# Compressed attention values as a block diagonal: one product for two query tiles

## The chip, the cores and the metric

The kernel runs on one core of a Trainium2 chip. Its time is the device time of one execution in microseconds (us), taken as the median of several runs. A core has five engines that run side by side and meet only through semaphores: TensorE (PE, with its weight loads listed apart as PEld), VectorE (DVE), ScalarE (ACT), GpSimd (POOL) and SyncE (SP), which here only issues transfers.

## What is computed

A decoder block: two attention mixers, a merge, then a mixture of experts. The change is in one branch of one mixer, the compressed branch of the sparse attention. Keys and values of 1024 tokens are compressed to 63 rows per key group (64 with a row of zeros), and each of the eight heads attends over them:

```python
def nsa_attention(...):
    kc = compress_blocks(tr(k_cmp), pe_k, w1_k, w2_k)      # 63 rows of 64
    vc = compress_blocks(tr(v_cmp), pe_v, w1_v, w2_v)
    ...
        dc = (t[:, None] - cmp_end[None, :]).astype(jnp.float32)
        lc = jnp.einsum('bghqd,bgnd->bghqn', qb, kc) * scale - slopes * dc
        pc = masked_softmax(lc, dc >= 0)
        oc = jnp.einsum('bghqn,bgnd->bghqd', pc, vc)
    ...
        return gb[..., 0:1] * oc + gb[..., 1:2] * osel + gb[..., 2:3] * ow
```

## The kernel before, in words

Both mixers run in one block of the program (`mixers`), as a list of units. A unit is one head, one tile of 128 query tokens and one branch. Heads go in eight pairs: pairs 0 to 3 are the forgetting attention, pairs 4 to 7 the sparse attention, h is 0 or 1 within a pair. The compressed branch (CMP) is different from the others: it is one unit per head for all eight tiles together, since 8 tiles by 64 compressed rows fill the same 512 columns that one tile of another branch does. It is the first unit of each head, so there are eight of them.

Every engine walks the same list by an order that is written out by hand. TensorE does, for the unit n in turn: `scores(n + 2)`, then `turn(n)` (transposes of the probabilities, L761), then `weigh(n - 1)` (probabilities times values, L786, or L777 for CMP). VectorE adds the bias to the scores (`add_bias`, L1090 or L1084 to L1087), ScalarE takes the exponential (`exps`, L936 or L932) and copies transposed probabilities out of PSUM (L881, tile `at_PT`), GpSimd does the small vectors of the softmax, and VectorE at last scales the weighed values into `at_y` (`combine`, L1133 for CMP). When a pair is finished, its `at_y` is transposed too (`turn_y`, L796) and copied out by ScalarE (L881) and VectorE (L1147); that falls just ahead of the `weigh` of the next pair's first unit, so the CMP unit of h = 0 has `turn_y` ahead of it in pairs 4 to 7 and the one of h = 1 has not.

In the CMP unit a transpose turns 128 columns, which are two tiles of 64 compressed rows: the first tile's probabilities come to lie on partitions 0 to 63 of `at_PT`, the second's on 64 to 127. The values `cmp_v` hold the same 64 rows twice, on both halves of the partitions. `weigh` then multiplies tile by tile, eight products of 64 rows by 64 columns: first the four of the lower half, then, after a wait for these to be complete (`half_weighed`), the four of the upper half. So that the two halves of one transpose don't write the same PSUM bank, the scores are laid out in another order than the tiles' own (`slot` in L740), and the table of distances and the gates are read in that order too. All of these are fp32, and each fp32 product of the program stands in the trace as two loads of weights and two products.

Of the kernel before, what the change touches and what calls it, by code (L numbers as in the profile page):

```python
# [18 lines left out]
ALU = mybir.AluOpType  # L19
# [7 lines left out]
P = 128  # L27
# [525 lines left out]
class Mixers:  # L553


    def __init__(self, nc, ctx, plan, w, room, gates, early):
        sb, ps, sem = allocator(nc, ctx)
        self.plan, self.w, self.gates, self.early = plan, w, gates, early
        self.S = [ps(f"at_S{s}", [P, S]) for s in range(2)]
        self.T = [ps(f"at_T{s}", [P, 512]) for s in range(2)]  # L560
        self.O = [ps(f"at_O{s}", [P, 512]) for s in range(2)]
        self.X = [sb(f"at_X{s}", [P, S]) for s in range(RING)]
        self.PT = [sb(f"at_PT{s}", [P, S]) for s in range(2)]
        self.y, self.yT = sb("at_y", [P, NT, P]), sb("at_yT", [P, S])
        self.q = [sb(f"at_q{h}", [P, S], F32R) for h in range(2)]
        self.k_hi = [sb(f"at_kh{h}", [P, S], F32R) for h in range(2)]
        self.k_lo = [sb(f"at_kl{h}", [P, S], F32R) for h in range(2)]
        self.v = [sb(f"at_v{s}", [P, NT * 2, HD]) for s in range(2)]
        self.low, self.rsum, self.rmax, self.inv, self.fac = (
            sb(f"at_{n}", [P, RING]) for n in ("low", "rsum", "rmax", "inv", "fac"))  # L570
        self.c_low, self.c_rsum, self.c_rmax, self.c_inv, self.c_fac = (
            sb(f"at_c_{n}", [P, NT]) for n in ("low", "rsum", "rmax", "inv", "fac"))
        self.kc, self.vc = sb("cmp_kc", [P, 2 * HD], F32R), sb("cmp_v", [P, HD])
        self.mask_f, self.mask = sb("fox_mask_f", [P, P]), sb("fox_mask", [P, P], F32R)
        self.W_WIN = WINDOW + P
        self.X_SEL, self.X_WIN, self.X_CMP = 0, S, S + self.W_WIN
        W_TAB = self.W_TAB = S + self.W_WIN + NT * HD
        self.dist = room[:, 0:W_TAB]
        self.bias = room[:, W_TAB:3 * W_TAB].rearrange("p (h n) -> p h n", h=2)
        self.decay = room[:, W_TAB:W_TAB + 2 * S].rearrange("p (h n) -> p h n", h=2)  # L580
        self.kvc = room[:, 3 * W_TAB:3 * W_TAB + S]
        rest = room[:, 3 * W_TAB + S:]
        self.hid, self.cube, self.act_out = (rest[:, n * HD:n * HD + N_CMP] for n in range(3))
        self.hidT = rest[:, 3 * HD:4 * HD]
        (self.scored, self.read, self.probs, self.guarded, self.inverted, self.gated, self.turned, self.weighed,
         self.combined, self.w_hi_done, self.w_lo_done, self.projected, self.y_stored, self.masked, self.made,
         self.decayed, self.blanked, self.tables, self.cmp_pe, self.cmp_act, self.cmp_dve, self.step,
         self.half_weighed) = (
            sem(f"at_{n}") for n in ("scored", "read", "probs", "guarded", "inverted", "gated", "turned", "weighed",
                                     "combined", "w_hi_done", "w_lo_done", "projected", "y_stored", "masked", "made",  # L590
                                     "decayed", "blanked", "tables", "cmp_pe", "cmp_act", "cmp_dve", "step",
                                     "half_weighed"))
        self.out = {A: sem("at_out_a"), V: sem("at_out_d")}
        self.proj = {A: sem("at_proj_a"), V: sem("at_proj_d")}
        self.small = Small(self, early, sem)
# [29 lines left out]
def mixers_pe(pe, g, a, h_hi, h_lo):  # L625
# [97 lines left out]
    def scores(n):  # L723
        u = plan.units[n]
        q = next(item for item in plan.items if item.pair == u.pair and item.kind == "q")
        if n == plan.first[u.pair]:
            for who in (A, V):
                pe.wait_ge(a.proj[who], q.j * PIECES + 3)
            if u.pair >= 4 and u.pair % 2 == 0:
                pe.wait_ge(a.cmp_dve, (u.pair - 4) // 2 * C_DVE + C_DVE)  # L730
            if n == 0:
                pe.wait_ge(a.masked, 4)
        if n > 0 and u.h == 1 and plan.units[n - 1].h == 0:
            for who in (A, V):
                pe.wait_ge(a.proj[who], (q.j + 1) * PIECES)
        a.wait_for_s(pe, u.s)
        out = a.S[u.s % 2]
        if u.br == CMP:
            for i in range(NT):
                slot = i // 4 * 4 + i % 2 * 2 + i // 2 % 2  # L740
                last = pe.matmul(out[:, slot * P:(slot + 1) * P], a.q[u.h][:, i * P:(i + 1) * P], a.kc[:, :],
                                 start=True, stop=True)
            last.then_inc(a.scored, 1)
            return
        b = u.h if u.br == FOX else BRANCH[u.br] - 1
        tile = slice(u.i * P, (u.i + 1) * P)
        for lo, hi in u.chunks:
            keys = slice(u.k0 + lo, u.k0 + hi)
            pe.matmul(out[:, lo:hi], a.q[u.h][:, tile], a.k_hi[b][:, keys], start=True, stop=False)  # L749
            if u.br == FOX and hi == u.nk:  # L750
                pe.matmul(out[:, hi - P:hi], g.ident_r[:, :], a.mask[:, :], start=False, stop=False)
            last = pe.matmul(out[:, lo:hi], a.q[u.h][:, tile], a.k_lo[b][:, keys], start=False, stop=True)  # L752
        last.then_inc(a.scored, 1)
# [10 lines left out]
    def weigh(n):  # L764
# [6 lines left out]
                wait_for_chunk(pe, a, plan.c_of["v", u.pair, half])  # L771
        out, v = a.O[n % 2], a.values(u.pair)
        if u.br == CMP:
            for half, rows in enumerate((LOW, HIGH)):
                for b in range(NT // 2):
                    i = b // 2 * 4 + half * 2 + b % 2
                    last = pe.matmul(out[:, i * HD:(i + 1) * HD], a.PT[n % 2][rows, b * P:(b + 1) * P], a.vc[rows, :],  # L777
                                     start=True, stop=True)
                if half == 0:
                    last.then_inc(a.half_weighed, 1)  # L780
                    pe.wait_ge(a.half_weighed, (u.pair - 4) * 2 + u.h + 1)
            last.then_inc(a.weighed, 1)
            return
        b = u.h if u.br == FOX else BRANCH[u.br] - 1
# [39 lines left out]
def mixers_act(act, a):  # L824
# [77 lines left out]
    def compress_out(grp):  # L902
        act.wait_ge(a.cmp_pe, grp * C_PE + 2)
        kc, vc = a.O[0][LOW, 2 * P:2 * P + HD], a.O[0][LOW, 3 * P:3 * P + HD]
        act.activation(a.kc[LOW, 0:HD], kc, ACT.Copy).then_inc(a.cmp_act, 1)
        act.activation(a.kc[HIGH, 0:HD], kc, ACT.Copy).then_inc(a.cmp_act, 1)
        act.activation(a.vc[LOW, :], vc, ACT.Copy).then_inc(a.cmp_act, 1)
        act.activation(a.vc[HIGH, :], vc, ACT.Copy).then_inc(a.cmp_act, 1)

    def hook(pair):  # L910
        if pair == 4:
            act.wait_ge(a.made, 8)
            act.wait_ge(a.blanked, 1 + 16 * BLANK_ROWS // P)
        for item in plan.items_of(pair):
            if item.kind == "q" and pair >= 4:
# [265 lines left out]
def mixers_pool(pool, a):  # L1181
# [13 lines left out]
    def gate(n):  # L1195
        u = plan.units[n]
        pool.wait_ge(a.inverted, n + 1)
        wait(pool, a.combined, n - RING + 1)
        column = ((u.pair - 4) * 2 + u.h) * 3 + BRANCH[u.br]
        if u.br == CMP:  # L1200
            pool.tensor_tensor(a.c_fac[:, :].rearrange("p (J r c) -> p J c r", J=2, r=2),
                               a.c_inv[:, :].rearrange("p (J c r) -> p J c r", J=2, c=2),
                               a.gates[:, :, column].rearrange("p (J r c) -> p J c r", J=2, r=2), ALU.mult
                               ).then_inc(a.gated, 1)
        else:
            c = slice(n % RING, n % RING + 1)
            pool.tensor_tensor(a.fac[:, c], a.inv[:, c], a.gates[:, u.i, column:column + 1], ALU.mult).then_inc(a.gated, 1)
# [11 lines left out]
def mixers(nc, g, d, plan, w, early, h_hi, h_lo, gates, fsum_dram, yb_dram, ya_dram, spare_rows, room):  # L1219


    with ExitStack() as ctx:
# [62 lines left out]
        def _(pool):  # L1285
# [10 lines left out]
            pool.memset(a.mask_f[:, :], 0.0).then_inc(a.masked, 1)  # L1296
            pool.memset(zero, 0.0).then_inc(a.blanked, 1)
            pool.memset(a.hidT[:, :], 0.0).then_inc(a.made, 1)
            pool.wait_ge(a.masked, 1)

            pool.affine_select(out=a.mask_f[:, :], in_=a.mask_f[:, :], compare_op=ALU.is_ge, fill=2.0 ** 99, base=0,
                               pattern=[[-1, P]], channel_multiplier=1).then_inc(a.masked, 1)
            tab = dict(allow_small_or_imprecise_dtypes=True, channel_multiplier=1)
            dist, X_SEL, X_WIN, X_CMP, W_WIN = a.dist, a.X_SEL, a.X_WIN, a.X_CMP, a.W_WIN
            BLOCKS = [[4 * P, 2], [P, 2], [2 * P, 2], [-CMP_STRIDE, HD]]
            pool.iota(dist[:, X_SEL:X_SEL + S], pattern=[[-1, S]], base=S - P, **tab).then_inc(a.made, 1)
            pool.iota(dist[:, X_WIN:X_WIN + W_WIN], pattern=[[-1, W_WIN]], base=WINDOW, **tab).then_inc(a.made, 1)
            pool.iota(dist[:, X_CMP:], pattern=BLOCKS, base=1 - CMP_LEN, **tab).then_inc(a.made, 1)
            pool.wait_ge(a.made, 4)

            def keep(lo, hi, pattern, base, mult):
                pool.affine_select(out=dist[:, lo:hi], in_=dist[:, lo:hi], compare_op=ALU.is_ge, fill=BIG,
# [2 lines left out]
            keep(X_SEL, X_SEL + S, [[-1, S]], S - P, 1)  # L1315
            keep(X_WIN, X_WIN + W_WIN, [[-1, W_WIN]], WINDOW, 1)
            keep(X_CMP, a.W_TAB, BLOCKS, 1 - CMP_LEN, 1)
            pool.wait_ge(a.made, 6)
            keep(X_WIN, X_WIN + W_WIN, [[1, W_WIN]], -1, -1)
            mixers_pool(pool, a)  # L1320

# [1167 lines left out]
```

## Time and profile before

| | |
|---|---|
| median of 3 runs | 2028.72 us (2025.56 to 2031.43) |
| the profiled execution | 2029.31 us, span 2027.5 us |
| busy share of the span | PE 90%, PEld 72%, DVE 59%, ACT 50%, POOL 14% |
| the two mixers | about 77 to 807 us of the span |
| sparse attention, pairs 4 to 7 | about 424 to 807 us |
| the eight CMP products (L777) | first 437.2, last 776.9 us |
| mean granted TensorE clock | 0.949 of full speed |

The page says which engine is busy and how much; it does not say what a stage waits for. For that the instructions of a stage are read in order of time, each with the idle time of its engine ahead of it and what ended that.

### The profile page before, as it was taken

To read this page: it belongs to the slowest core of one execution; us is meant where nothing else is said; L and a number is where in the kernel's file an instruction comes from. 1 tells how busy PE (TensorE), PEld (TensorE's weight loads), DVE (VectorE), ACT (ScalarE), POOL (GpSimd) and SP (SyncE) were. 2 spreads that over 40 slices of the span, in tenths; PEclk is the share of its full clock that TensorE was granted. 3 is DMA by queue.
4 is the path that set the end of the run, shared out by engine and by line. 5 is a ranking of instruction groups with operands and counts; after the bars stand their busy time and mean duration, and the time that the engine had idled before them with its cause. 6 is when DMAs were issued, how large, how long until landed. Compare 5 with 4: busy or idle time off the path is not lost. (4 is left out here: it accounts for less than half of the span.)

```text
span 2027.5 us, 27768 instructions
## 1 busy us (share of the span) xinstructions
PE 1834.7 (90%) x9304; PEld 1459.4 (72%) x9304; DVE 1198.2 (59%) x1959; ACT 1006.7 (50%) x1365; POOL 288.6 (14%) x506
## 2 busy tenths in 40 slices
PE   5899999999999999799999999379999999999970
PEld 2588898889888988566666444268777877787750
DVE  1544554445643655356654322568888888888856
ACT  2443554446644665121111232058777777777744
POOL 0200000001110211000000011022222222222104
PEclk9899999989999989899999999579999999999985
DMA  6351201110100000756553611269999999999947
GB/s 252 53 198 43 63 30 45 32 32 1 32 11 22 12 12 12 218 155 155 145 143 78 239 62 52 93 237 391 400 398 398 398 400 398 398 398 399 388 156 249
DMA packets 239026, 364.94 MB, mean 180 GB/s; under 512 B 27331, under 2 KB 125643, under 8 KB 238932
## 3 DMA queue, kind: packets, MB, share of 16 engines
q1 hardware_dynamic: 225778, 315.52, 45.2%
q0 software_dynamic: 7200, 26.22, 3.5%
q10 hardware_dynamic: 5956, 22.03, 2.7%
q8 instruction: 51, 0.84, 0.2%
q14 instruction: 41, 0.34, 0.1%
HBM read 325.97 MB, written 37.78 MB: 179 GB/s over the span
## 5 line engine op out<-in xcount | busy, mean ns | idle before, releaser
L2266 DVE TENSOR_TENSOR w_lo<-room,w_hi 128x2048 fp32r<-128x2048 f32 x102 | 233.3, 2287 | 34.1 <-ACT w_hi L2164 34.1
L786 PE MATMUL at_O<-at_v,at_PT 128*128 128x64 f32 x1632 | 212.5, 277 | 0.2 <-ACT at_PT L881 0.2
L2164 ACT ACTIVATE w_hi<-room 128x2048 fp32r<-128x2048 f32 x102 | 195.2, 1913 | 26.4 <-DMA room<-in_w_exp_down_dram 21.0
L786 PEld LDWEIGHTS at_O<-at_v,at_PT 128*128 128x128 f32 x1632 | 206.8, 199 | 0.6 <-ACT at_PT L881 0.5
L2266 DVE TENSOR_TENSOR w_lo<-wup,w_hi 128x2048 fp32r<-128x2048 f32 x68 | 155.8, 2293 | 60.5 <-ACT w_hi L2164 60.5
L881 ACT ACTIVATE at_PT<-at_T 128x512 f32<-128x512 f32 (+3 forms) x230 | 111.1, 497 | 146.8 <-PE at_T L761 145.3
L2164 ACT ACTIVATE w_hi<-wup 128x2048 fp32r<-128x2048 f32 x68 | 130.2, 1918 | 106.1 <-DMA wup<-in_w_exp_up_dram 86.5
L1090 DVE CUSTOM_DVE_ANT_0 at_X<-at_S,room 128x128 f32<-128x128 f32 (+5 forms) x192 | 138.7, 723 | 45.5 <-PE at_S L752 44.0
L936 ACT ACTIVATE at_X<-at_X,at_low 128x128 f32<-128x128 f32 (+5 forms) x192 | 143.1, 745 | 13.3 <-DVE at_low L1090 12.1
L671 PE MATMUL at_S<-h_hi,mix_hi 128*128 128x512 f32 x352 | 139.5, 396 | 0.0
L761 PE MATMUL at_T<-ident,at_X 128*128 128x128 f32 x848 | 131.3, 279 | 6.7 <-DVE at_v L1036 2.9
L673 PE MATMUL at_S<-h_hi,mix_lo 128*128 128x512 f32 x352 | 137.3, 390 | 0.0
L672 PE MATMUL at_S<-h_lo,mix_hi 128*128 128x512 f32 x352 | 137.1, 389 | 0.0
L2080 PE MATMUL GP<-w_hi,xT_hi 128*128 128x512 f32 x272 | 111.0, 408 | 17.3 <-DVE xT_lo L2259 17.2
L1480 DVE SCALAR_TENSOR_TENSOR mod_ffn<-mg_wada,csilu,mod_ffn 128x128 f32 (+1 forms) x256 | 104.7, 409 | 35.9 <-DMA mg_wada<-in_w_ada_dram 25.9
L1426 PE MATMUL mg_ps<-h_hi,mix_hi 128*128 128x512 f32 x256 | 107.6, 420 | 13.9 <-DVE mix_lo L1468 9.3
L1571 PE MATMUL oM<-w_out_sb,mt 128*128 128x512 f32 x256 | 115.0, 609 | 3.2 <-DMA w_out_sb<-in_w_out_dram 2.5
L2111 PE MATMUL YP<-w_hi,aT_hi 128*128 128x512 f32 x272 | 109.7, 403 | 8.6 <-DVE aT_lo L2277 8.6
L2050 POOL COPY idx<-ids 128x1 uint32 x34 | 50.4, 1482 | 447.0 <-PE TX L2070 413.7
L749 PE MATMUL at_S<-at_kh,at_q 128*128 128x512 f32 (+3 forms) x288 | 113.2, 393 | 0.0
L761 PEld LDWEIGHTS at_T<-ident,at_X 128*128 128x128 f32 x848 | 99.0, 143 | 16.3 <-DVE at_v L1036 3.4
L2080 PE MATMUL UP<-w_hi,xT_hi 128*128 128x512 f32 x272 | 109.4, 402 | 0.0
(325 smaller groups left out, 3902.5 us busy)
## 6 DMA issues: line engine op xcount, KB each, us to landing
wup<-in_w_exp_up_dram SPq DMA_DIRECT2D x34, 2048.0 KB, 10.7
room<-in_w_exp_down_dram SPq DMA_DIRECT2D x34, 2048.0 KB, 11.2
wgate<-in_w_exp_gate_dram SPq DMA_DIRECT2D x17, 2048.0 KB, 11.6
room<-in_w_exp_gate_dram SPq DMA_DIRECT2D x17, 2048.0 KB, 11.6
expert_rows<-mod_ffn ACTq DMA_DIRECT2D x34, 512.0 KB, 6.2
mix_raw<-in_w_in_dram SPq DMA_DIRECT2D x32, 512.0 KB, 4.9
mg_wada<-in_w_ada_dram SPq DMA_DIRECT2D x32, 512.0 KB, 4.1
wada<-in_w_ada_dram SPq DMA_DIRECT2D x4, 2048.0 KB, 22.8
```

The source lines that it names most:

```text
L671: pe.matmul(out[:, cols], hi[:, k, :], h_hi[:, k, cols], start=(k == 0), stop=False)
L672: pe.matmul(out[:, cols], hi[:, k, :], h_lo[:, k, cols], start=False, stop=False)
L673: last = pe.matmul(out[:, cols], lo[:, k, :], h_hi[:, k, cols], start=False, stop=(k == ND - 1))
L749: pe.matmul(out[:, lo:hi], a.q[u.h][:, tile], a.k_hi[b][:, keys], start=True, stop=False)
L761: last = pe.transpose(a.T[c % 2][:, b - lo:b - lo + P], a.X[n % RING][:, b:b + P], g.ident[:, :])
L786: last = pe.matmul(out[:, 0:HD], a.PT[n % 2][:, off:off + P], v[:, 2 * ((u.k0 + off) // P) + b, :], start=(off == 0), stop=(off + P >= u.nk))
L936: act.activation(x, x, ACT.Exp, bias=a.low[:, c], scale=-1.0, accum_out=a.rsum[:, c]).then_inc(a.probs, 1)
L1090: dve.tensor_tensor_reduce(out=x, in0=a.S[u.s % 2][:, 0:u.nk], in1=a.bias_of(u), scale=1.0, scalar=3e38, op0=ALU.add, op1=ALU.min, accum_o ...
L1571: last = pe.matmul(M[s][:, cols], mt[s][:, k, :], w[:, k, cols], start=(k == 0), stop=(k == ND - 1))
L2080: pe.matmul(out, xT_hi[:, k, :], hi[:, cols], start=(k == 0), stop=False)
L2164: act.activation(w_hi[n][:, part], raw[:, part], ACT.Copy).then_inc(hi_done, 1)
L2266: dve.tensor_tensor(w_lo[n][:, part], raw[:, part], w_hi[n][:, part].bitcast(F32), ALU.subtract).then_inc(lo_done, 1)
```

## The change

`cmp_v` becomes 128 by 128: the 64 rows of values stand twice, as two blocks on the diagonal, and the rest is zero (cleared once by a new `memset` on GpSimd). One product of 128 rows by 128 columns then gives both tiles that a transpose turned, side by side. `weigh` has four products in place of eight, the wait between the halves goes with its semaphore, and scores, distances and gates are in the tiles' natural order.

```diff
-        self.kc, self.vc = sb("cmp_kc", [P, 2 * HD], F32R), sb("cmp_v", [P, HD])
+        self.kc, self.vc = sb("cmp_kc", [P, 2 * HD], F32R), sb("cmp_v", [P, 2 * HD])
...
             for i in range(NT):
-                slot = i // 4 * 4 + i % 2 * 2 + i // 2 % 2
-                last = pe.matmul(out[:, slot * P:(slot + 1) * P], a.q[u.h][:, i * P:(i + 1) * P], a.kc[:, :],
+                last = pe.matmul(out[:, i * P:(i + 1) * P], a.q[u.h][:, i * P:(i + 1) * P], a.kc[:, :],
                                  start=True, stop=True)
...
         if u.br == CMP:
-            for half, rows in enumerate((LOW, HIGH)):
-                for b in range(NT // 2):
-                    i = b // 2 * 4 + half * 2 + b % 2
-                    last = pe.matmul(out[:, i * HD:(i + 1) * HD], a.PT[n % 2][rows, b * P:(b + 1) * P], a.vc[rows, :],
-                                     start=True, stop=True)
-                if half == 0:
-                    last.then_inc(a.half_weighed, 1)
-                    pe.wait_ge(a.half_weighed, (u.pair - 4) * 2 + u.h + 1)
+            for b in range(0, NT * HD, P):
+                last = pe.matmul(out[:, b:b + P], a.PT[n % 2][:, b:b + P], a.vc[:, :], start=True, stop=True)
             last.then_inc(a.weighed, 1)
...
-        act.activation(a.vc[LOW, :], vc, ACT.Copy).then_inc(a.cmp_act, 1)
-        act.activation(a.vc[HIGH, :], vc, ACT.Copy).then_inc(a.cmp_act, 1)
+        act.activation(a.vc[LOW, LOW], vc, ACT.Copy).then_inc(a.cmp_act, 1)
+        act.activation(a.vc[HIGH, HIGH], vc, ACT.Copy).then_inc(a.cmp_act, 1)
...
-            pool.tensor_tensor(a.c_fac[:, :].rearrange("p (J r c) -> p J c r", J=2, r=2),
-                               a.c_inv[:, :].rearrange("p (J c r) -> p J c r", J=2, c=2),
-                               a.gates[:, :, column].rearrange("p (J r c) -> p J c r", J=2, r=2), ALU.mult
-                               ).then_inc(a.gated, 1)
+            pool.tensor_tensor(a.c_fac[:, :], a.c_inv[:, :], a.gates[:, :, column], ALU.mult).then_inc(a.gated, 1)
...
             pool.memset(a.hidT[:, :], 0.0).then_inc(a.made, 1)
+            pool.memset(a.vc[:, :], 0.0).then_inc(a.made, 1)
             pool.wait_ge(a.masked, 1)
...
-            BLOCKS = [[4 * P, 2], [P, 2], [2 * P, 2], [-CMP_STRIDE, HD]]
+            BLOCKS = [[P, NT], [-CMP_STRIDE, HD]]
```

TensorE around the CMP unit of h = 0 in pair 4, in the program before: transposes of a probability tile, of the finished pair's `at_y`, the eight products, then the next unit's scores and transposes.

```order
L761 MATMUL at_T<-ident,at_X 128x128 x2
L796 MATMUL at_T<-ident,at_y 128x128 [waits at_out_a,at_combined]
L796 MATMUL at_T<-ident,at_y 128x128 x3
L796 MATMUL at_T<-ident,at_y 128x128 [waits at_out_a]
L796 MATMUL at_T<-ident,at_y 128x128 x3
L777 MATMUL at_O<-cmp_v,at_PT 128x64 [waits at_out_a,at_out_d,at_combined]
L777 MATMUL at_O<-cmp_v,at_PT 128x64 x3
L777 MATMUL at_O<-cmp_v,at_PT 128x64 [waits at_half_weighed]
L777 MATMUL at_O<-cmp_v,at_PT 128x64 x3
L749 MATMUL at_S<-at_kh,at_q 128x128 [waits at_read]
```

The same place in the changed program, where L787 is the transpose of `at_y`, L772 the CMP product and L746 the scores.

```order
L758 MATMUL at_T<-ident,at_X 128x128 x2
L787 MATMUL at_T<-ident,at_y 128x128 [waits at_out_a,at_combined]
L787 MATMUL at_T<-ident,at_y 128x128 x3
L787 MATMUL at_T<-ident,at_y 128x128 [waits at_out_a]
L787 MATMUL at_T<-ident,at_y 128x128 x3
L772 MATMUL at_O<-cmp_v,at_PT 128x128 [waits at_out_a,at_out_d,at_combined]
L772 MATMUL at_O<-cmp_v,at_PT 128x128 x3
L746 MATMUL at_S<-at_kh,at_q 128x128 [waits at_read]
```

Nothing moved but the products themselves: eight of 64 columns became four of 128, and the wait on `at_half_weighed` is gone. On VectorE, ScalarE and SyncE no instruction is added, removed or moved.

## Rows read from the trace of the kernel before

**Rows 1.** A window: length, busy PE, PEld, DVE, ACT, POOL; PE clock, DMA.

```profile
500.00:600.00 100.00, 97.79 (x688) 88.89 (x687) 52.72 (x169) 57.69 (x124) 13.95 (x70) 1.00 0.08 20
```

**Rows 2.** Waits of PE from 430 to 780: total, times, longest.

```profile
PE at_T L796 <- ACT at_PT L881: 2.0, 4, 0.5
PE at_T L761 <- DVE at_yT L1147: 1.7, 3, 0.6
```

**Rows 3.** The line of the CMP products, L777: durations in ns; who waited.

```profile
L777 PE MATMUL at_O<-cmp_v,at_PT x128: 272/272/388, 437.2 to 777.0; 64*128 64x64 f32 x128
...
  DVE at_y L1133: 23.0, 8
```

**Rows 4.** Timeline at h = 1 of pair 4: start, length, engine, [idle before].

```profile
475.79 0.74 PEld L761 LDWEIGHTS at_T<-ident,at_X 128*128 128x128 f32 x7
...
476.70 0.96 PEld L777 LDWEIGHTS at_O<-cmp_v,at_PT 64*128 64x128 f32 x8 [0.17 <-issue]
...
477.70 0.20 ACT L936 ACTIVATION_READ_ACCUMULATOR at_X<-at_X,at_low 128x1 f32 x1
...
478.89 0.19 PEld L749 LDWEIGHTS at_S<-at_kh,at_q 128*128 128x128 f32 x1
...
479.14 0.53 PEld L761 LDWEIGHTS at_T<-ident,at_X 128*128 128x128 f32 x5
```

**Rows 5.** Timeline at h = 0 of pair 4.

```profile
436.15 0.86 PEld L796 LDWEIGHTS at_T<-ident,at_y 128*128 128x128 f32 x8 [0.72 <-issue]
...
437.17 0.96 PEld L777 LDWEIGHTS at_O<-cmp_v,at_PT 64*128 64x128 f32 x8 [0.17 <-issue]
...
438.33 0.96 PEld L777 LDWEIGHTS at_O<-cmp_v,at_PT 64*128 64x128 f32 x8 [0.20 <-PE at_O L777]
...
439.47 0.69 DVE L1133 TENSOR_TENSOR at_y<-at_O,at_c_fac 128x512 f32<-128x512 f32 x1 [4.18 <-PE at_O L777]
...
440.08 0.68 DVE L1147 COPY at_yT<-at_T 128x512 f32<-128x512 f32 x1
...
440.81 0.14 PEld L761 LDWEIGHTS at_T<-ident,at_X 128*128 128x128 f32 x1 [0.79 <-DVE at_yT L1147]
```

**Rows 6.** Timeline: loads of fp32 products of 64 columns behind transposes.

```profile
432.26 0.42 PEld L761 LDWEIGHTS at_T<-ident,at_X 128*128 128x128 f32 x4
...
432.65 1.86 PEld L786 LDWEIGHTS at_O<-at_v,at_PT 128*128 128x128 f32 x16
```

**Rows 7.** Timeline: fp32 products of 36 columns, in the routing.

```profile
1212.23 1.95 PE L1585 MATMUL oL<-w_router,h2T 128*128 128x36 f32 x16 [0.88 <-ACT h2T L1624]
```

**Rows 8.** Timeline in the merge: loads of fp32 products of 512 columns.

```profile
826.62 0.19 PEld L1434 LDWEIGHTS mg_ps<-mg_ya,w_o 128*128 128x128 f32 x1 [0.24 <-issue]
827.05 0.19 PEld L1434 LDWEIGHTS mg_ps<-mg_ya,w_o 128*128 128x128 f32 x1 [0.24 <-issue]
```

**Rows 9.** Windows from L777 of h = 0 to L777 of h = 1.

```profile
437.17:476.70 39.53, 38.92 (x275) 36.95 (x274) 24.31 (x78) 22.25 (x55) 6.22 (x32) 0.87 0.18 41
524.19:559.65 35.46, 34.61 (x275) 32.28 (x275) 24.53 (x80) 23.40 (x57) 6.23 (x32) 1.00 0.17 46
649.12:688.62 39.50, 38.89 (x275) 36.95 (x274) 24.02 (x78) 22.51 (x55) 6.22 (x32) 0.87 0.15 41
736.12:774.98 38.86, 38.80 (x275) 36.78 (x274) 24.73 (x80) 23.11 (x57) 6.22 (x32) 0.87 0.04 15
```

**Rows 10.** Windows at half clock, first and last of three.

```profile
441.14:451.38 10.24, 10.24 (x48) 10.05 (x47) 4.63 (x19) 5.21 (x17) 1.56 (x8) 0.50 0.44 106
...
738.07:748.31 10.24, 10.24 (x48) 9.73 (x48) 4.38 (x16) 3.25 (x11) 1.19 (x6) 0.50 0.13 52
```

**Rows 11.** Timeline at the start of the mixers.

```profile
82.46 0.21 POOL L1296 MEMSET fox_mask_f<- 128x128 f32 x1
...
85.01 4.08 DVE L1006 TENSOR_TENSOR mix_lo<-mix_raw,mix_hi 128x512 fp32r<-128x512 f32 x4
...
91.29 0.19 PEld L671 LDWEIGHTS at_S<-h_hi,mix_hi 128*128 128x128 f32 x1
```

More of the change, by code:

```diff
@@ L586, in __init__ @@
          self.combined, self.w_hi_done, self.w_lo_done, self.projected, self.y_stored, self.masked, self.made,
-         self.decayed, self.blanked, self.tables, self.cmp_pe, self.cmp_act, self.cmp_dve, self.step,
-         self.half_weighed) = (
+         self.decayed, self.blanked, self.tables, self.cmp_pe, self.cmp_act, self.cmp_dve, self.step) = (
             sem(f"at_{n}") for n in ("scored", "read", "probs", "guarded", "inverted", "gated", "turned", "weighed",
                                      "combined", "w_hi_done", "w_lo_done", "projected", "y_stored", "masked", "made",
-                                     "decayed", "blanked", "tables", "cmp_pe", "cmp_act", "cmp_dve", "step",
-                                     "half_weighed"))
+                                     "decayed", "blanked", "tables", "cmp_pe", "cmp_act", "cmp_dve", "step"))
         self.out = {A: sem("at_out_a"), V: sem("at_out_d")}
@@ L906, in compress_out @@
         act.activation(a.kc[HIGH, 0:HD], kc, ACT.Copy).then_inc(a.cmp_act, 1)
-        act.activation(a.vc[LOW, :], vc, ACT.Copy).then_inc(a.cmp_act, 1)
-        act.activation(a.vc[HIGH, :], vc, ACT.Copy).then_inc(a.cmp_act, 1)
+        act.activation(a.vc[LOW, LOW], vc, ACT.Copy).then_inc(a.cmp_act, 1)
+        act.activation(a.vc[HIGH, HIGH], vc, ACT.Copy).then_inc(a.cmp_act, 1)
     def hook(pair):
         if pair == 4:
-            act.wait_ge(a.made, 8)
+            act.wait_ge(a.made, 9)
             act.wait_ge(a.blanked, 1 + 16 * BLANK_ROWS // P)
@@ L1308, in _ @@
             pool.iota(dist[:, X_CMP:], pattern=BLOCKS, base=1 - CMP_LEN, **tab).then_inc(a.made, 1)
-            pool.wait_ge(a.made, 4)
+            pool.wait_ge(a.made, 5)
             def keep(lo, hi, pattern, base, mult):
@@ L1317, in _ @@
             keep(X_CMP, a.W_TAB, BLOCKS, 1 - CMP_LEN, 1)
-            pool.wait_ge(a.made, 6)
+            pool.wait_ge(a.made, 7)
             keep(X_WIN, X_WIN + W_WIN, [[1, W_WIN]], -1, -1)
```

## The prediction

> **What bounds the kernel now.** I read the page first, for the engines' shares, and then left it: the change touches eight places of the sparse attention, and what counts is what limits that stretch. The window there shows TensorE busy for 97.8 of 100 us at full clock, VectorE and ScalarE for little more than half [rows 1]. Next the list of TensorE's waits from 430 to 780 us: five rows, of which these are the two largest, none over 2.0 us in total, so under 10 us of 350 [rows 2]. So TensorE is the bound here, and what shortens its own row of instructions shortens the stage. No other engine hides it.
>
> Then the line of the CMP products. It has 128 products (eight units, eight products, two instructions each), and VectorE stands idle 23.0 us in eight waits for them, 2.9 us a time [rows 3]. Last the order of time around two of the eight, one of each kind: h = 1, where the products stand between transposes and scores [rows 4], and h = 0, where `turn_y` is ahead of them and VectorE's `combine` and copy of `at_yT` behind [rows 5]. There the reader is to see three pieces in each unit: an idle of 0.17 us ahead of the first load of 64 rows, two groups of eight loads, and 0.20 us between the groups, which is the wait for the lower half.
>
> All phases behind the mixers begin when their block ends, so I let a gain in it pass to the end in full.
>
> **Pace of a product.** The trace has no fp32 product of 128 columns that isn't a transpose, so its price is bounded. From below: products of 64 columns go at (1.86 − 0.19) / 15 = 0.111 us each, load to load [rows 6], and products of 36 columns at (1.95 − 0.27) / 15 = 0.112 us [rows 7], with 0.27 for the length of the last one as in [rows 3]. Fewer columns don't make it faster, so at these widths the load sets the pace, not the columns. From above: products of 512 columns come every 0.43 us, with 0.24 us idle between loads [rows 8]; there the columns set it, at 0.43 / 512 = 0.84 ns each. By that 128 columns need 0.107 us, just under the load's 0.111. I take 0.111; the ends are 0.111 and 0.43.
>
> The idle of 0.17 us I take as gone: where loads of 128 rows follow transposes of 128 rows there is none [rows 6], and after the change every load here has 128 rows. If it stays, the sum loses up to 4 × 0.17 = 0.7 us.
>
> **The four units of h = 1** [rows 4]. The last of seven transposes loads at 475.79 + 0.74 − 0.14 = 476.39, so the next load can come at 476.49 (transposes go at 0.10). Eight loads end at 476.49 + 8 × 0.111 = 477.38, where before the scores came at 478.89: 1.51 us on TensorE's row. The scores take 0.25 us up to the next transposes, as before (478.89 to 479.14), so these could start at 477.63. But they need ScalarE's exponential, whose last piece ends at 477.70 + 0.20 = 477.90. With 0.05 us from one engine to the next (440.08 + 0.68 to 440.81 in [rows 5]) they start at 477.95, not 479.14. The gain is 1.19 us, and a wait of some 0.3 us on ScalarE comes in its place. Four units: 4.8 us.
>
> **The four units of h = 0** [rows 5]. Here VectorE is on the path: `combine` (439.47) waits for the last product, the copy of `at_yT` stands behind it in VectorE's order, and TensorE's fifth transpose waits for that copy (440.81, idle 0.79). The next load after `turn_y` can come at 436.15 + 0.86 − 0.14 + 0.10 = 436.97, the eighth at 436.97 + 7 × 0.111 = 437.75. Before, the eighth load of the second group was at 438.33 + 0.96 − 0.19 = 439.10, and VectorE began 0.37 us later. So it begins at 438.12, 1.35 us sooner, and the copy and the transpose behind it move by the same. Four units: 5.4 us.
>
> **What costs nothing.** The new memset on GpSimd has the size of the one that took 0.21 us, and stands ahead of the mask on which VectorE's first splits wait; these end at 85.01 + 4.08 = 89.09, and TensorE takes up the projections that need them at 91.29 [rows 11]. That is 2.2 us of cover. Without it the cost would be 0.2 us, once. Scores, distances and gates in another order are the same instructions of the same shapes. ScalarE's two copies into `cmp_v` are the same too.
>
> The sum is 4.8 + 5.4 = 10.2 us. Against the profiled execution's own 2029.31 us (0.6 above the median of the runs shown, inside their spread of 5.9) this gives 2019.1.
>
> **The clock.** Three times in these pairs the granted clock goes from 2.4 to 1.2 GHz, for 10.24 us each [rows 10]. Each time it is 2 to 4 us behind the first CMP load of h = 0, in pairs 4, 6 and 7, and never behind one of h = 1. The price is in the trace: from the CMP products of h = 0 to those of h = 1 the same 275 products take 35.46 us in pair 5, without a fall, and 39.53, 39.50 and 38.86 in the others [rows 9]. So a fall costs 3.4 to 4.1 us, and I take 4.0. What TensorE does ahead of it is light: from the `turn_y` loads to the products that resume after the copy, 436.15 to 440.88, it has transposes, small products and two idles [rows 5]. The change takes 1.35 of these 4.7 us out. If the chance of a fall (three of four) goes with the length of the light stretch, 3 × 3.4 / 4.7 = 2.2 falls stay. That is an estimate from one execution and the weakest step here. I choose two: one fall less, 4.0 us. Forecast: 2019.1 − 4.0 = **2015.1 us**.
>
> **The rivals.**
> Falls otherwise: all three stay, 2019.1; two go, 2011.1; all go, 2007.1; one comes in pair 5 as well, 2023.1. For each of these speaks that the three runs before differ by up to 5.9 us, more than one fall, with the same instructions.
>
> Twice the columns, twice the pace: load and product don't overlap in these short fp32 products, and each costs 0.111 + 0.107 = 0.218 us. At h = 1 the scores come at 476.49 + 8 × 0.218 = 478.23, the transposes at 478.48, a gain of 0.66; at h = 0 the eighth load is 7 × 0.107 = 0.75 later, a gain of 0.60. Together 5.0 us, 2024.3, about no change. Against it: at 512 columns the loads do lie under the products [rows 8].
>
> A page's rule comes to the same end: the Trainium skill, "TensorE: Matmul & The Clock Gate", section "Back-to-back issue gap", gives N / 2.4 ns and a small constant from one product to the next, so that eight products of twice the width take what sixteen took, and only the idles between them go. The trace doesn't agree at this width, where 36 and 64 columns have one pace [rows 6, 7].
>
> Slower: a product of 128 columns costs as much as one of 512, 0.43 us. At h = 1 that is 476.49 + 8 × 0.43 + 0.25 = 480.18, 1.04 later than before; at h = 0 7 × 0.32 − 1.35 = 0.9 later. Four of each: 7.7 us, 2037.0. It decides from 0.30 us a product, where 476.49 + 8 × 0.30 + 0.25 reaches 479.14. What speaks for it is only that no such product is in the trace.
>
> It doesn't do what it says: the gain of each unit comes back as a wait on ScalarE's or VectorE's next piece, 2029. The 0.3 us above is such a wait; a larger one isn't to be seen, since both are idle nearly half the time [rows 1].
>
> **How the numbers follow.** One or two falls fewer 0.42, the same three 0.26, none left 0.10, one more 0.06, no overlap 0.08, gain hidden 0.04, slower 0.04. About 0.3%, 6 us, is what a measurement of this kernel can tell from no change. Faster by more (under 2023): the first three and half of the fourth, 0.81. Within: the other half, no overlap and hidden, 0.15. Slower 0.04. The range goes from no fall left, 2007, to no overlap, 2024, and leaves out about 0.16; at a given number of falls the sum itself is good to about 1.5 us.
>
> **What would show it.** In the profile of the changed kernel: 64 CMP products in place of 128, load to load at 0.111, no idle ahead of the first load and none between groups; VectorE's eight waits for them down from 23.0 to about 12 us (eight times 1.35 less, as at h = 1 the last product too ends that much sooner); a new wait of some 0.3 us of the transposes on ScalarE's exponential at h = 1; pairs without a fall some 34.1 us from h = 0 to h = 1 (35.46 less 1.35); and the windows at half clock counted again. It would be wrong if the product's pace is above 0.15, if TensorE waits where it didn't, or if the falls are three or more.

## The result, and the profile after

The changed kernel took 2005.88 us (median of 4 runs, 2004.3 to 2009.4), the kernel before on the same chip 2030.08 (2025.6 to 2034.2). The ratio is 0.988, with a 95% interval of 0.986 to 0.991: 23.5 us faster, more than the 14 forecast and 1.1 us under the range. Run again on another chip in the last group below, the ratio was 0.990 (0.986 to 0.993).

The profiled execution has a span of 2007.7 us. Here is the line of the CMP products, now L772, in the form of [rows 3]:

```profile
L772 PE MATMUL at_O<-cmp_v,at_PT x64: 275/275/275, 439.0 to 759.0; 128*128 128x128 f32 x64
...
  DVE at_y L1124: 14.1, 8
```

64 products in place of 128, each as long as before (275 ns against 272), and VectorE waits 14.1 us for them instead of 23.0 (about 12 was forecast: seven of the eight waits shrank by 1.3 to 1.4 us, the one in pair 6 grew from 3.5 to 3.8, behind a stretch at half clock told of below). The timeline at h = 1 of pair 4, to set beside [rows 4]:

```profile
472.95 0.97 PEld L772 LDWEIGHTS at_O<-cmp_v,at_PT 128*128 128x128 f32 x8
473.85 0.19 PEld L746 LDWEIGHTS at_S<-at_kh,at_q 128*128 128x128 f32 x1
...
474.10 0.53 PEld L758 LDWEIGHTS at_T<-ident,at_X 128*128 128x128 f32 x5
```

From load to load it is (0.97 − 0.19) / 7 = 0.111 us, with no idle ahead of the first load and none within; the scores' load comes 0.90 us after the first CMP load where it was 2.19. By the N / 2.4 rule of the Trainium skill that the prediction named ("TensorE: Matmul & The Clock Gate", section "Back-to-back issue gap"), which the section gives for an isolated product, twice the width would have meant nearly twice the time from one product to the next. In this stream of loads and products the trace has one time, 0.111 us, at 64 and at 128 columns. At h = 0 of pair 4, beside [rows 5]:

```profile
438.03 0.86 PEld L787 LDWEIGHTS at_T<-ident,at_y 128*128 128x128 f32 x8 [0.72 <-issue]
...
438.85 0.97 PEld L772 LDWEIGHTS at_O<-cmp_v,at_PT 128*128 128x128 f32 x8
...
440.05 0.69 DVE L1124 TENSOR_TENSOR at_y<-at_O,at_c_fac 128x512 f32<-128x512 f32 x1 [2.88 <-PE at_O L772]
...
440.66 0.68 DVE L1138 COPY at_yT<-at_T 128x512 f32<-128x512 f32 x1
...
441.39 0.14 PEld L758 LDWEIGHTS at_T<-ident,at_X 128*128 128x128 f32 x1 [0.98 <-DVE at_yT L1138]
```

From the first `turn_y` load to the fifth transpose it takes 3.36 us (438.03 to 441.39) instead of 4.66 (436.15 to 440.81): 1.30 us. The stages from h = 0 to h = 1 answer to [rows 9], and the last two rows run from h = 1 to the next h = 0, in pairs 4 and 5; the eighth column is the granted clock.

```profile
438.85:472.95 34.10, 33.11 (x268) 31.17 (x267) 23.70 (x77) 22.15 (x54) 6.11 (x31) 1.00 0.21 48
518.94:553.11 34.17, 33.18 (x269) 31.21 (x268) 24.36 (x79) 23.45 (x56) 6.12 (x31) 1.00 0.17 48
643.85:677.95 34.10, 33.11 (x268) 31.17 (x267) 23.41 (x77) 22.49 (x54) 6.11 (x31) 1.00 0.17 47
723.94:758.11 34.17, 33.18 (x269) 31.21 (x268) 24.37 (x79) 23.45 (x56) 6.11 (x31) 1.00 0.05 17
...
472.95:518.94 45.99, 44.69 (x324) 41.22 (x323) 25.39 (x83) 31.11 (x63) 7.44 (x38) 1.00 0.01 1
553.11:643.85 90.74, 89.09 (x545) 79.45 (x543) 37.96 (x107) 41.34 (x83) 7.44 (x38) 0.96 0.02 7
```

All four stages are at full clock now: 34.1 us against 35.5 without a fall and 38.9 to 39.5 with one. The stretch from h = 1 of pair 4 to h = 0 of pair 5 was 47.49 in the kernel before:

```profile
476.70:524.19 47.49, 46.12 (x331) 42.28 (x330) 25.21 (x81) 31.14 (x63) 7.33 (x37) 1.00 0.01 1
```

So the direct gain is 35.46 − 34.13 = 1.33 us at h = 0 and 47.49 − 45.99 = 1.50 at h = 1, that is 4 × 1.33 + 4 × 1.50 = 11.3 us. The other half is the clock: the three falls of [rows 10], 4.07 + 4.04 + 3.40 = 11.5 us by [rows 9], are gone. But a new fall stands ahead of the CMP products of pair 6, behind a wait for `at_v`, in this execution and in the profile of the second run:

```profile
636.70:643.60 6.90, 6.70 (x32) 6.22 (x31) 2.46 (x9) 2.49 (x5) 1.05 (x5) 0.51 0.00 1
```

The stretch around it takes 90.74 us; the kernel before has 89.47 there at full clock, and 1.50 less would be 87.97. So the new fall takes 2.8 us back. Together 11.3 + 11.5 − 2.8 = 20.0 us, and the two profiled executions are 2029.31 − 2009.44 = 19.9 us apart. The medians are 24.2 us apart; these 4 us more lie within the spread of the executions.

### The profile page after: what moved, and what is told of

Read it like the earlier page. It is cut to its first block and busy times, and to the rows that moved or that the text cites. A ratio compares the mean times of both kernels' runs of the same rounds, so it can differ in the third digit from the quotient of the medians.

```text
span 2007.7 us, 27641 instructions
## 1 busy us (share of the span) xinstructions
PE 1813.2 (90%) x9240; PEld 1439.9 (72%) x9240; DVE 1196.4 (60%) x1959; ACT 1007.2 (50%) x1365; POOL 288.7 (14%) x507
## 5 line engine op out<-in xcount | busy, mean ns | idle before, releaser
L777 PE MATMUL at_O<-at_v,at_PT 128*128 128x64 f32 x1632 | 204.9, 270 | 1.0 <-ACT at_PT L872 1.0
L777 PEld LDWEIGHTS at_O<-at_v,at_PT 128*128 128x128 f32 x1632 | 198.2, 193 | 2.1 <-ACT at_PT L872 1.9
L758 PE MATMUL at_T<-ident,at_X 128*128 128x128 f32 x848 | 129.9, 277 | 8.0 <-ACT at_PT L872 3.0
L758 PEld LDWEIGHTS at_T<-ident,at_X 128*128 128x128 f32 x848 | 98.1, 142 | 18.0 <-DVE at_yT L1138 3.9
L746 PE MATMUL at_S<-at_kh,at_q 128*128 128x512 f32 (+3 forms) x288 | 110.4, 383 | 0.0
```

The costliest lines, as they stand in the source:

```text
L758: last = pe.transpose(a.T[c % 2][:, b - lo:b - lo + P], a.X[n % RING][:, b:b + P], g.ident[:, :])
L777: last = pe.matmul(out[:, 0:HD], a.PT[n % 2][:, off:off + P], v[:, 2 * ((u.k0 + off) // P) + b, :], start=(off == 0), stop=(off + P >= u.nk))
```

## The experiments

The theory after the result: two halves, 11 us of shorter rows on TensorE and 11 us of falls that no longer come. The first is read off the stages. What had to be told apart was why the falls went. The falls counted are those in the four stages from h = 0 to h = 1. All edits but the filler's and the first are made to the changed kernel; all times were taken beside runs of the kernel before on the same chip. "Direct" in the table at the end is worked out from the stages of each profile as above.

**The order of tiles alone.**

```diff
-                slot = i // 4 * 4 + i % 2 * 2 + i // 2 % 2
...
-                    i = b // 2 * 4 + half * 2 + b % 2
+                    i = 2 * b + half
```

> The kernel before with the natural order of tiles alone; its eight products of 64 rows and the wait between the halves stay. My theory (the gain is products, stalls and falls of the clock): no change, within 4 us of before, since no instruction changes its size; two to four falls to 1.2 GHz in pairs 4 to 7, stages from h = 0 to h = 1 of 35.5 us without a fall and 39.5 with one. Rival (the order of tiles carries part of the gain, by the gates' plain access or by PSUM's order): faster by more than 6 us.

Measured: ratio 1.001 (0.998 to 1.004), no change. Its profile has a fall in all four stages, pair 5 among them, for 3.4 to 4.9 us each against 35.46. Pairs 4 and 5:

```profile
436.23:475.58 39.35, 38.74 (x275) 36.80 (x275) 24.28 (x78) 22.26 (x55) 6.28 (x32) 0.87 0.18 41
523.05:563.43 40.38, 40.32 (x275) 38.12 (x274) 25.05 (x80) 23.23 (x57) 6.28 (x32) 0.83 0.15 40
```

The natural order is worth nothing by itself. What is said of the other order ahead of the prediction, that it keeps the two halves out of one PSUM bank, is not borne out: in either order all eight products write the one tile `at_O` of 512 fp32 columns, and the time is the same. Products of 64 rows by 64 columns had a fall behind them in seven of eight stages of the two profiles.

**Products of 128 rows and 64 columns, eight of them.**

```diff
-                last = pe.matmul(out[:, b:b + P], a.PT[n % 2][:, b:b + P], a.vc[:, :], start=True, stop=True)
+                for half in range(2):
+                    last = pe.matmul(out[:, b + half * HD:b + (half + 1) * HD], a.PT[n % 2][:, b:b + P],
+                                     a.vc[:, half * HD:(half + 1) * HD], start=True, stop=True)
```

> The changed kernel with eight products of 128 rows and 64 columns in place of four of 128 columns: the wait between halves and the idle at 64 rows are gone, the number of loads is that of before. My theory: the sixteen loads go at 0.111, the gain against before is 0.6 us at h = 1 and 0.5 at h = 0, 4.3 us in all, and as the light stretch behind turn_y is only half a microsecond shorter, two or three falls stay: 2022 to 2026 where before is 2030. Rival (it is the 64 rows that make the clock fall, not the length of the stretch): no fall at h = 0, 2012 to 2015. Second rival (products of 128 columns are what is dense enough): falls as before, four or three.

Measured: ratio 0.993 (0.991 to 0.996), 14.0 us. The direct part is as forecast, 35.0 and 46.9 us for the two kinds of stage, 4.4 us. The rest is falls: there is none in the four stages, as the rival of the 64 rows had it. The theory of length fails here; half a microsecond less had been priced at one fall at most.

**Pauses, and products made twice.** The same length of stretch, once idle and once dense.

```diff
+                if b < 3 * P:
+                    last.then_inc(a.paused, 1)
+                    pe.wait_ge(a.paused, ((u.pair - 4) * 2 + u.h) * 3 + b // P + 1)
```

> The changed kernel with a wait of TensorE on its own product behind each of the first three products of a unit, as the wait between halves was. By the row of before a pause costs 0.28 us (0.39 instead of 0.11 from load to load), so 0.84 a unit: at h = 0 all of it, at h = 1 some 0.55, since 0.3 was spent on the wait for ScalarE: 5.5 us in all, 2011 to 2012 where the changed kernel has 2006. If falls go with the length of the light stretch (theory), one or two come back, 4 us each: 2015 to 2020. If they went for another reason (rival), the time stays at 2011 to 2012 with no fall behind h = 0.

Measured: ratio 0.994 (0.991 to 0.996), 13.2 us. TensorE pauses 24 times for 6.0 us:

```profile
L772 PE MATMUL at_O<-cmp_v,at_PT x64: 275/275/377, 436.3 to 764.0; 128*128 128x128 f32 x64
...
  PE at_O L772: 6.0, 24
```

```profile
436.17:471.24 35.07, 33.91 (x269) 31.40 (x267) 23.70 (x77) 22.16 (x54) 6.16 (x31) 1.00 0.20 46
```

The stage is 35.1 us in all four places, nearly that of before without a fall, and yet no fall comes in any. The length of the stretch is not what decides. By the stages the pauses cost 11.3 − 3.7 = 7.6 us, not 5.5: at h = 1 there was no wait for ScalarE that could hide a part.

```diff
-                last = pe.matmul(out[:, b:b + P], a.PT[n % 2][:, b:b + P], a.vc[:, :], start=True, stop=True)
+                for twice in range(2):
+                    last = pe.matmul(out[:, b:b + P], a.PT[n % 2][:, b:b + P], a.vc[:, :], start=True, stop=True)
```

> The changed kernel with each of the four products made twice into the same place, so as many loads as before, all of 128 rows and 128 columns, back to back. Price by the pace of 0.111: 0.89 us a unit at h = 0, 0.6 at h = 1, 6.0 us in all. The stretch is as long as in the kernel with pauses but dense. Theory: no fall comes back, 2012 where the changed kernel has 2006; stages from h = 0 to h = 1 of 35.0 us. Rival (any longer stretch brings the falls back): 2016 to 2024. Second rival (load and product in series): the pace is 0.22 and the price twice as much, 2018.

Measured: ratio 0.992 (0.989 to 0.994), 16.9 us; stages of 35.0 us as forecast, no fall. The time from load to load stays 0.111 us: four more products, eight loads, make a unit's row of loads 0.89 us longer.

**Half of the rows.** The lower 64 rows alone, with the changed kernel's columns and loads, once and twice. The second kernel has the first's edit inside the loop of two that is shown above.

```diff
-                last = pe.matmul(out[:, b:b + P], a.PT[n % 2][:, b:b + P], a.vc[:, :], start=True, stop=True)
+                last = pe.matmul(out[:, b:b + P], a.PT[n % 2][LOW, b:b + P], a.vc[LOW, :], start=True, stop=True)
```

> The changed kernel with its four products of 128 columns taken over the lower 64 rows alone, so the second tile of each transpose is left out and comes out as zero. Loads, columns and waits are those of the changed kernel, the stretch is as short. Price if only the idle at 64 rows comes back (0.17 us ahead, 0.15 behind): 0.3 us a unit, 2.6 us. Theory of the first runs (falls need products that fill half of the rows): falls come back behind h = 0, two or more, and it is 8 to 12 us slower than the changed kernel beside that, 2016 to 2021 where before is 2029. Rival (falls went with the wait between the halves or with the number of products): no fall, 2008.

> The kernel with each product made twice, over the lower 64 rows alone (the second tile of each transpose is left out). Against the kernel with products made twice over all rows, which took 2012.6 and had no fall behind h = 0, only the number of rows differs. Price of the idle at 64 rows: 2.6 us, 2015. If the rows make the falls: 2019 to 2027, with two to four falls; if the products' number or columns in the stretch matter and not their rows: no fall, 2015.

Measured: ratios 0.991 (0.988 to 0.993) and 0.994 (0.992 to 0.996), 19.1 and 12.4 us, with stages at full clock:

```profile
436.67:470.98 34.31, 33.52 (x268) 31.28 (x267) 23.86 (x78) 22.11 (x55) 6.28 (x32) 1.00 0.20 48
```

```profile
441.98:477.18 35.20, 34.41 (x276) 32.16 (x275) 23.88 (x78) 22.11 (x55) 6.29 (x32) 1.00 0.20 46
```

No fall in the eight stages, so half-filled rows alone don't bring them either; the theory formed on the first group fell. The idle of 0.17 us ahead of the first load is back in both (1.3 us in eight), which shows that it belongs to products of 64 rows.

**More work in the kernel before.** Its 64 rows, its 64 columns and its wait are kept; four products that nobody reads are put behind them at h = 0.

```diff
             last.then_inc(a.weighed, 1)
+            if u.h == 0:
+                for _ in range(4):
+                    pe.matmul(a.O[(n + 1) % 2][:, 2 * P:3 * P], g.ident[:, :], g.ident[:, :], start=True, stop=True)
```

> The kernel before, all of its products of 64 rows and its waits kept, with four products of the identity by itself (128 rows, 128 columns, fp32) added behind the CMP products of h = 0, into a part of PSUM that nobody reads. They take 8 x 0.111 = 0.89 us, of which 0.79 lie in the idle ahead of the fifth transpose. Theory (a fall is worth 4 us and comes where TensorE's rows are light): the falls behind h = 0 go, in most of four places, and more work makes it faster: 2029 - 11 + 1 = 2018 to 2022. Rival (the 64 rows in themselves bring the falls, whatever stands behind them): falls stay, 2029 to 2031.

Measured: ratio 0.995 (0.993 to 0.997), 9.7 us faster by sixteen more products. The stages:

```profile
436.11:471.61 35.50, 35.20 (x283) 33.13 (x282) 23.93 (x78) 21.98 (x55) 6.23 (x32) 1.00 0.20 46
519.10:554.68 35.58, 35.28 (x283) 33.17 (x282) 24.60 (x80) 23.28 (x57) 6.22 (x32) 1.00 0.17 46
...
727.13:762.70 35.57, 35.27 (x284) 33.17 (x283) 24.57 (x80) 23.30 (x57) 6.23 (x32) 1.00 0.04 16
```

All four stages take 35.5 to 35.6 us at full clock: the fillers cost next to nothing, as they lie in the idle ahead of the fifth transpose, and the falls are gone. So 9.7 us, with an interval of 6 to 13, is the price of what stood behind the four units of h = 0.

**The wait between the halves, with full rows.**

```diff
-            for b in range(0, NT * HD, P):
-                last = pe.matmul(out[:, b:b + P], a.PT[n % 2][:, b:b + P], a.vc[:, :], start=True, stop=True)
+            for half in range(2):
+                for b in range(0, NT * HD, P):
+                    last = pe.matmul(out[:, b + half * HD:b + (half + 1) * HD], a.PT[n % 2][:, b:b + P],
+                                     a.vc[:, half * HD:(half + 1) * HD], start=True, stop=True)
+                if half == 0:
+                    last.then_inc(a.half_weighed, 1)
+                    pe.wait_ge(a.half_weighed, (u.pair - 4) * 2 + u.h + 1)
```

> Eight products of 128 rows and 64 columns with the wait between the halves, in the order of before: only the 64 rows of before are missing, and the idles of 0.17 and 0.15 us at their two ends. By the loads 0.32 us a unit less than before, 8 x 0.3 = 2.5 us, stages of 35.2 us. If the wait or the narrow columns bring the falls, they are back in two to four places: 2024 to 2028 where before is 2030. If it takes the half-filled rows as well, no fall: 2016 to 2018.

Measured: ratio 0.994 (0.992 to 0.997), 12.0 us. Only the rows are other than before, and with them the idles at their two ends; the stages are 35.2 us, 0.25 less than before without a fall, all at full clock:

```profile
438.48:473.69 35.21, 34.22 (x277) 32.13 (x276) 23.70 (x77) 22.16 (x54) 6.11 (x31) 1.00 0.20 46
```

So neither the wait nor the narrow columns bring the falls where the rows are full.

| kernel | direct, us | measured, us | left for the clock, us | falls in the four stages |
|---|---|---|---|---|
| changed | 11.3 | 23.5 | 12 | 0 |
| order alone | 0 | −2 | −2 | 4 (before: 3) |
| 128 rows, 64 columns | 4.4 | 14.0 | 10 | 0 |
| pauses | 3.7 | 13.2 | 10 | 0 |
| twice | 4.1 | 16.9 | 13 | 0 |
| half rows | 9.0 | 19.1 | 10 | 0 |
| half rows twice | 1.9 | 12.4 | 11 | 0 |
| filler | −0.3 | 9.7 | 10 | 0 |
| 128 rows, 64 columns, wait | 2.3 | 12.0 | 10 | 0 |

The third column is the ratio's distance from one times 2030; its interval is some 5 us to either side. The fourth is the difference. It is 10 to 13 us wherever no fall stands in the four stages, about what three falls cost by [rows 9]. Falls elsewhere are contained in it: the changed kernel and those with pauses, products made twice and half rows have one of 3.4 to 6.8 us ahead of pair 6.

That the falls went is not the luck of one profile each. Averaged over all executions, the granted clock is 0.946 to 0.949 for the kernel before in the three groups, 0.947 with the order alone, and 0.953 to 0.957 for all the others. An estimate from these clocks: the kernel before spends 207 to 219 us of its whole time at half clock, the others 27 to 40 us less, which is three to four stretches of 10.24 us.

**A faster version.** First VectorE's copy of `at_yT` ahead of `combine`:

```diff
+        for pair in plan.finishes(n):
+            evict_y(pair)
         if n >= 1:
             combine(n - 1)
```

> The changed kernel with VectorE's copy of at_yT ahead of its combine of the CMP unit. In the changed kernel's trace TensorE's fifth transpose waits 0.98 us at h = 0 for that copy, which waits for combine. Theory: the copy starts as soon as at_y is turned, some 0.9 us earlier, the wait goes: 4 x 0.9 = 3.6 us faster than the changed kernel, 2002, and no fall behind h = 0. Rival: the wait moves to the copy of the other chunk or to combine, which now starts behind the copy: no change, 2006.

Measured: ratio 0.988 (0.985 to 0.990) to before. The stages at full clock are 33.1 us, 1.0 less than in the changed kernel, so the wait went; 4 us can't be told from the changed kernel by the ratios of two chips, and the profiled execution has a stretch of 10 us at half clock at 631, ahead of pair 6. Then both copies, with the changed kernel beside it:

```diff
+            if plan.units[n + 2].pair in (1, 2, 3, 4, 6):
+                copy_values(plan.units[n + 2].pair)
             add_bias(n + 2)
-            if plan.units[n + 2].pair in (1, 2, 3, 4, 6):
-                copy_values(plan.units[n + 2].pair)
```

> The changed kernel once more, beside the two others of this group on one chip: 23 us under before, no fall behind h = 0 in its profile, stages of 34.1 us.

> The changed kernel with two steps of VectorE moved ahead: the copy of at_yT ahead of combine (4 x 1.0 us by the stages of the run that did this alone, 33.1 against 34.1), and the copy of the turned values ahead of the next unit's bias, for which TensorE waits 6.3 us in four places of the trace before. Theory: both waits go, 4 + 4 to 6 us, and the fall to 1.2 GHz that stood behind the wait for the values of pair 6 goes in part: 1994 to 1998 where the changed kernel has 2006. Rival: the bias comes later by the copy, and with it ScalarE's exponential and the transposes, so the wait only changes its name: 2002.

Measured: 2004.05 us (ratio 0.985, 0.982 to 0.989) against 2013.08 for the changed kernel in the same group, whose ratio is 0.990 and whose stages are 34.1 us again, without a fall. By the medians that is 9 us, where 8 to 10 were forecast. The two intervals touch, but the slowest of the six executions of the one, 2007.3, lies under the fastest of the six of the other, 2008.5. TensorE's waits of this kernel from 100 to 810 us have no row for `at_v` on VectorE any more; in the changed kernel that row is there (`PE at_T L758 <- DVE at_v L1027`, 2.9 us in two waits). The 6.3 us in four places of the expectation count the same two waits twice, 2.9 us of the products and 3.4 of their loads. Some 1.6 us come back as waits on `at_PT` and `at_X`, and no fall stands ahead of pair 6: from h = 1 of pair 5 to h = 0 of pair 6 it takes 87.9 us instead of 90.7.

## Why the prediction was wrong

**What bounds the stage, and that the gain passes on: right.** TensorE's waits stayed small, the largest row 3.0 us in total from 430 to 780 us, and the gain of the stages is found again in the time: 20.0 us by the stages, 19.9 between the two profiled executions.

**The pace of a product of 128 columns: right**, 0.111 us from load to load. Right too is that the idle of 0.17 us goes when the rows are 128.

**h = 0: right within 0.05 us.** 1.35 forecast, 1.30 and 1.33 measured.

**h = 1: the wait for ScalarE is not there.** The step "they need ScalarE's exponential, whose last piece ends at 477.90" took the wrong piece. ScalarE does the exponential of the next unit ahead of the copies of this one, so the piece at 477.41 is that of one unit later; in the changed kernel the transposes load at 474.10 while this piece runs up to 474.35. The gain is 1.50 us, not 1.19. With it the sum, 10.2 in the prediction, is 11.3.

**The clock: the step that failed.** "If the chance of a fall (three of four) goes with the length of the light stretch, 3 × 3.4 / 4.7 = 2.2 falls stay", and the choice of two. None of the three stayed, in the profile of either run of the changed kernel, and this took 11.5 us where 4.0 were forecast. The kernel with pauses refutes the length: its stage is 0.4 us shorter than before, which by the proportion would leave 3 × 4.3 / 4.7 = 2.7 falls, and there was none. The prediction had no place for a fall elsewhere; the one ahead of pair 6 costs 2.8 us. The case "all go" stood in the text with a chance of 0.10 and 2007.1 us; with the sum as measured it would have been 2006. That the median is 2005.9 is in part luck: the new fall is not in that sum, the profiled execution took 2009.4, and on the other chip the median was 2013.1. The price of a fall, 4.0 us, fits the stages of the order alone, 3.4 to 4.9. The filler's 9.7 us agree in size; by the granted clocks of that group some 39 us at half clock went with it, which would be 2.6 us for each stretch of 10.24.

**What the falls stood behind.** Products of 64 rows by 64 columns with the wait between them had one behind them in seven of eight stages. Each of these changes was enough to end them: the rows (with the wait and the columns kept), the columns and the wait together (with 64 rows kept), or, with all kept, the idle behind them by a filler. Why it takes all of them together stays open. Taking the wait alone, or the narrow columns alone, away from the products of 64 rows was not tried, so which of the two matters there is not shown.

**The range** was too narrow at its lower end: its end was the forecast's sum with no fall, without room for an error in the sum.

## What to carry to other kernels

Where a stage is bound by TensorE, count the stretches at half clock in its profile and price one by setting a stage with it beside an equal stage without. Ask of a change whether it takes all of them, before estimating how many by proportion: here the falls of like stretches went together. Half-filled, narrow fp32 products cost as much per load as full ones here, 0.111 us, so filling the other half with zeros was free, and a few products in the idle time behind a thin stretch paid by themselves.

## What the runs showed of the hardware

- Added work made the kernel before faster: sixteen products that nobody reads, 9.7 us less, and its four stages have none of the three falls from 2.4 to 1.2 GHz.
- Loads of fp32 products come every 0.111 us at 64 and 128 columns, and products of 36 columns every 0.112. At 64 rows it is the same, and there is 0.17 us of idle ahead of the first one behind products of 128 rows.
